# One PSUM bank instead of two for the two heads of a score step

### Which function is being tuned?

```python
qb = to_sub(q)                      # blocks of 128 queries
kk = with_prev(to_sub(k))           # each with its own and the previous block of keys
vv = with_prev(to_sub(v))
s = jnp.einsum('znqhd,znkhd->znhqk', qb, kk).astype(jnp.float32) * (Dh ** -0.5) + bias[None, None]
s = jnp.where(mask[None, :, None], s, -jnp.inf)
lse = jax.nn.logsumexp(s, axis=-1)
p = jnp.exp(s - lse[..., None])
o = jnp.einsum('znhqk,znkhd->znqhd', p.astype(v.dtype), vv)
```

### Which lines change?

A score step takes one misc bank instead of two. Both heads write it, side by side: the first to columns 0 to n\*128, the second to the next n\*128 (n is 1 or 2 key blocks, so 256 or 512 columns in all). A new semaphore, `qk_half`, makes TensorE wait before the second head's matmul until the first head's has ended. The step signals `misc_ready` once, after the second, and VectorE adds the bias of both heads in one instruction over both halves instead of in two.

```diff
         def stage(kind, i, slots):
             def place():
                 if slots is not None:
-                    slots[i] = take("misc", 2 if kind == "attend_qk" else 1)
+                    slots[i] = take("misc")
                 items.append(Item(kind, g=g, i=i, qk=qk, tr=tr, pv=pv))
             return place
...
-        sc_max, exp_done = sem("sc_max"), sem("exp_done")
+        qk_half, sc_max, exp_done = sem("qk_half"), sem("sc_max"), sem("exp_done")
...
                     s = sc[:, i % 2, 0:2 * nk].rearrange("p (h k) -> p h k", h=2)
-                    for h in range(2):
-                        dve.wait_ge(misc_ready, q + h + 1)
-                        dve.tensor_tensor(s[:, h, :], misc(q + h)[:, 0:nk],
-                                          bias2[:, 2 * a + h, :] if g == 2 else bias[:, 2 * a + h, 256 - nk:256], ALU.add)\
-                            .then_inc(left(q + h), 1)
+                    dve.wait_ge(misc_ready, q + 1)
+                    ins = dve.tensor_tensor(s, misc(q)[:, 0:2 * nk].rearrange("p (h k) -> p h k", h=2),
+                                            bias2[:, 2 * a:2 * a + 2, :] if g == 2 else bias[:, 2 * a:2 * a + 2, 256 - nk:256],
+                                            ALU.add)
+                    ins.then_inc(left(q), 1)
                     misc_evacuated(dve, q)
-                    misc_evacuated(dve, q + 1)
...
                     misc_slot(q)
-                    misc_slot(q + 1)
                     for h in range(2):
                         at_ = slice(64 * h, 64 * h + 64)
-                        pe.matmul(misc(q + h)[:, 0:n * P], qk[at_, a, P * sb:P * sb + P],
-                                  qk[at_, 2 + a, P * (sb + 1 - n):P * (sb + 1)], start=True, stop=True).then_inc(misc_ready, 1)
+                        if h:
+
+                            mm.then_inc(qk_half, 1)
+                            pe.wait_ge(qk_half, 16 * g + i + 1)
+                        mm = pe.matmul(misc(q)[:, h * n * P:(h + 1) * n * P], qk[at_, a, P * sb:P * sb + P],
+                                       qk[at_, 2 + a, P * (sb + 1 - n):P * (sb + 1)], start=True, stop=True)
+                    mm.then_inc(misc_ready, 1)
```

### Where does the old version spend its time?

One profiled execution on the slowest core, in us unless ns is written; L12 is line 12 of the kernel. 1 busy time (PEld: TensorE's weight loads), 2 busy tenths in 40 slices (PEclk: granted clock), 3 DMA queues, 4 the chain that ended last, 5 costly groups with the idle time before them and its releaser, 6 DMA issues.

```text
span 2719.4 us, 35656 instructions
## 1 busy us (share of the span) xinstructions
PE 2533.0 (93%) x16005; PEld 2411.7 (89%) x16005; DVE 961.0 (35%) x1556; ACT 571.4 (21%) x722; POOL 528.9 (19%) x175
## 2 busy tenths in 40 slices
PE   7798889688899999999999799997999999999996
PEld 4797778457899999999999799997999999999996
DVE  3465653346422222122224522436422222222226
ACT  3312223422411111111112311032311111111112
POOL 1321001100322211222112423111422211122220
PEclk8899999788999999999999899999999999999998
DMA  8112242563112221122212388310011111111101
GB/s 308 58 59 88 86 130 87 199 207 105 47 63 78 78 93 63 63 94 78 77 64 77 118 284 289 112 56 32 32 47 47 47 47 39 40 47 47 47 32 64
DMA packets 163522, 246.66 MB, mean 91 GB/s; under 512 B 5870, under 2 KB 150676, under 8 KB 162218
## 3 DMA queue, kind: packets, MB, share of 16 engines
q1 hardware_dynamic: 151078, 179.41, 20.1%
q0 software_dynamic: 3872, 60.82, 6.5%
q10 hardware_dynamic: 8420, 4.15, 0.5%
HBM read 225.69 MB, written 62.52 MB: 106 GB/s over the span
## 4 chain that ended last, share of the span: by engine, by line
PE 74%; DVE 3%; DMA 2%; issue 1%; ACT 1%; SPq 0%; DVEq 0%; ACTq 0%
PE ps L1845 67%; PE ps L1882 2%; PE ps L1956 1%; PE ps L1900 1%; DVE nt L1345 1%; DMA scratch_o<-o_rows 1%; DMA cache<-in_cache_b_kv 1%; DMA w_raw<-in_e_w_out 0%; PE ps L2097 0%; DVE h_lo L1371 0%; DVE nt L1354 0%; DVE tmp L1196 0%; PE ps L2086 0%; PE ps L1964 0%; DVE ln_t L1475 0%
## 5 line engine op out<-in xcount | busy, mean ns | idle before, releaser
L1688 POOL TENSOR_TENSOR w_lo<-w_raw,w_hi 128x2048 fp32r<-128x2048 f32 x93 | 435.5, 4683 | 1789.0 <-ACT w_hi L911 1789.0
L1845 PE MATMUL ps<-h_hi,w_hi 128*128 128x352 f32 x3024 | 667.8, 329 | 6.1 <-DVE h_lo L1213 3.4
L1845 PE MATMUL ps<-h_hi,w_lo 128*128 128x352 f32 x3024 | 653.6, 324 | 0.0
L1845 PE MATMUL ps<-h_lo,w_hi 128*128 128x352 f32 x3024 | 653.4, 324 | 0.0
L1845 PEld LDWEIGHTS ps<-h_hi,w_hi 128*128 128x128 f32 x3024 | 511.7, 190 | 27.0 <-issue 22.4
L1845 PEld LDWEIGHTS ps<-h_hi,w_lo 128*128 128x128 f32 x3024 | 520.7, 188 | 0.0
L1845 PEld LDWEIGHTS ps<-h_lo,w_hi 128*128 128x128 f32 x3024 | 516.2, 189 | 0.0
L1206 DVE SCALAR_TENSOR_TENSOR x<-ps,mod,x 128x704 f32<-128x704 f32 x448 | 315.5, 746 | 317.0 <-PE ps L1845 317.0
L1253 DVE TENSOR_TENSOR tmp<-ps,tmp 128x1056 f32<-128x1056 f32 x44 | 55.3, 1257 | 729.7 <-PE ps L1845 729.7
L911 ACT ACTIVATE w_hi<-w_raw 128x2048 fp32r<-128x2048 f32 x93 | 177.7, 1911 | 503.9 <-PE ps L1845 400.4
L1845 PE MATMUL ps<-mid_hi,w_hi 128*128 128x352 f32 x1248 | 274.6, 328 | 8.5 <-DVE acc_s L1207 5.2
(11 more groups left out here) (260 smaller groups left out, 1705.0 us busy)
## 6 DMA issues: line engine op xcount, KB each, us to landing
w_raw<-in_ada_w SPq DMA_DIRECT2D x48, 1024.0 KB, 6.6
w_raw<-in_ffn_w_gate_up SPq DMA_DIRECT2D x44, 1024.0 KB, 5.1
out_kv_sample<-in_cache_b_kv POOLq DMA_DIRECT2D x8, 4088.0 KB, 19.3
w_raw<-in_ffn_w_down SPq DMA_DIRECT2D x22, 1024.0 KB, 5.0
cache<-in_cache_b_kv SPq DMA_DIRECT2D x28, 512.0 KB, 6.2
w_raw<-in_e_w_in SPq DMA_DIRECT2D x11, 1024.0 KB, 5.7
w_raw<-in_o_w_in SPq DMA_DIRECT2D x10, 1024.0 KB, 10.2
out_kv_sample<-in_cache_b_kv POOLq DMA_DIRECT2D x8, 1016.0 KB, 6.4
```

Of the source, the lines that this page charges most:

```text
L1688: pool.tensor_tensor(w_lo[raw_of[u].slot], w_raw[raw_of[u].slot], w_hi[u % 2].bitcast(F32), ALU.subtract)\
L1845: mm = pe.matmul(big(t)[:, b, 0:BLK], wt, xt[:, k, b * BLK:b * BLK + BLK], start=(k == 0 and n == 0), stop=(k == K - 1 and n == 2))
```

### How long did it take before?

| | before |
|---|---|
| median of 3 runs | 2716.7 us (2713.47 to 2721.19) |
| time of the profiled execution | 2721.19 us |
| span in its trace | 2719.4 us |
| TensorE (PE) busy | 2533.0 us, 93% of the span |
| VectorE (DVE) busy | 961.0 us, 35% |
| ScalarE (ACT) busy | 571.4 us, 21% |
| GpSimd (POOL) busy | 528.9 us, 19% |
| chain that ended last | PE 74%, DVE 3%, DMA 2% |

### Did it help?

The kernel now needs 0.59% more time.

The changed kernel takes 2733.6 us (median of 4 runs, 2728.92 to 2735.57), the kernel before 2716.32 us (4 runs); the ratio is 1.0059, 95% interval 1.0043 to 1.0077. It is slower by about 16 us, beyond the range that was forecast.

What follows compares the result with a forecast made beforehand. The prediction took TensorE to bound the kernel through the two attention groups among the projections, held up by short PSUM bank waits. It summed 9.2 + 1 - 8.2, about 2 us less: 2714.5 us, range 2702 to 2727 us.

Steps and rivals of the forecast that it cites:

- 9.2 us of bank waits saved: Score matmuls' waits on token copy (3.5 us), output copy (2.9 us) and unnamed releases (2.8 us), claimed removed.
- 1 us for one addition in place of two: VectorE's single addition per score step saves some 3 us there; about 1 us may return as earlier bank releases.
- 8.2 us for 48 pauses of 0.17 us: Second head's matmul waits for the first in 48 pairs; 0.17 us idle each, nearly all on the path.
- the two ran back to back: Score step before the change: two heads' matmuls taken as running in sequence, the pair occupying 0.70 us.
- the 6.5 us wait at the start of the third group: Wait on the score addition, claimed not gained: expected to move to the next transpose, waiting for the same chain.
- 10.2 us: Claimed gains together: 9.2 us of score matmul waits removed and 1 us from earlier bank releases.
- the 2.8 us released by nothing that the profile names: Score matmuls' waits on unnamed releases, counted among the 9.2 us that one bank per pair would remove.
- The sentence on how it could end slower: Pause between heads nearer a matmul's whole latency, 0.4 us: 48 cost 19 us, less 9.2 gained, so 2726 us.

### Why was the prediction wrong?

It forecast about 2 us less, from 9.2 us of bank waits saved, 1 us for one addition in place of two, and 8.2 us for 48 pauses of 0.17 us. Measured were about 16 us more (ratio 1.0059, interval 1.0043 to 1.0077).

**The step that failed: "the two ran back to back".** The prediction took the 0.70 us of a pair of heads for two matmuls in sequence. They ran at the same time, one reading partitions 0 to 63, the other 64 to 127: before the change two records start within 0.05 us of each other, and afterwards one head alone occupies 0.70 us, as the pair had. With both heads made to read partitions 0 to 63 in the kernel before, and no wait put in, the distance from a pair's start to the next matmul grew from 0.63 to 1.06 us. The Trainium skill, "TensorEngine Tiling (Array Packing)", section "Key Properties", states that different tiles of the array can execute weight loads and matmuls in parallel; the trace agrees, with 0.70 us for a pair and 0.70 us for one head of it. The cue stood in the form of the operation, "64*128": a matmul of 64 rows, whose neighbour had the other 64.

**The main cause of the slowdown: the wait between the two heads.** Put into the kernel before by itself, with two banks and two additions kept, it made the kernel take 2743.0 us against 2719.58 us (ratio 1.0087, interval 1.0071 to 1.0104): by the medians more than the whole change, whose interval it overlaps. From its start to the next matmul, a step (the score matmuls of two heads) of 256 columns per head goes from 0.63 to 1.38 us, one of 128 columns from 0.42 to 0.96 us. There are 22 of the first kind and 26 of the second (88 and 104 records, four each), so an estimated 22 x 0.75 + 26 x 0.54 = 30.5 us more of TensorE's time. The estimate takes all steps at a granted clock of 1.00 (2.4 GHz); five of the narrow ones before ran at 0.50 (1.2 GHz), one of them right after the 6.5 us wait at the start of the third group, and there a step takes 0.73 us before and 1.57 us after the change. The wait costs in two ways, about equal here:

- *Lost overlap.* With both heads on the same half of the array (both reading partitions 0 to 63) and no wait, which stands here for heads that merely follow one another, steps took 1.06 and 0.64 us, and the kernel 2730.12 us (ratio 1.0041, about 11 us). This part grows with the columns: about 0.21 us per 128 fp32 columns of a head.
- *The wait for the end of the first matmul.* From there to the steps with the wait it is 1.38 less 1.06 and 0.96 less 0.64: 0.32 us at either size, so a fixed price at the full clock. In the device time it is 1.0087 less 1.0041, about 12.5 us. The prediction had priced it at 0.17 us, from the idle time shown between two rounds of 32-column matmuls in the sample attention; that gap measures idle weight loading, not the distance by which the next matmul falls back. Even the idle weight loading between the two heads came to 17.1 us over the 48 pairs of the changed kernel, 0.36 us each.

Of the 30.5 us in the steps, some 24 us reached the end. The trace of the kernel with the wait alone has shorter waits elsewhere than the one before, such as 1.5 in place of 2.9 us of the score matmuls on the output copy. This suggests that some of the lost time fell where TensorE would have waited anyway; it was not tested by itself.

**What the prediction had right in kind: one bank saves waits.** At equal step times (both heads reading partitions 0 to 63), one bank with one addition against two banks with two took 2722.93 us against 2730.12 us, by the ratios 0.28% or about 7.6 us, uncertain by some 5 us. The prediction had 10.2 us. That this is near is in part luck: in the trace the score matmul's waits on the token copy (3.5 us) and on the output copy (2.9 us) are gone after the change, but the 2.8 us released by nothing that the profile names, which it counted in too, stayed at 2.7 us, and 3.3 us of shorter waits, which it left out, went as well. The 2.8 us was misread: its two waits, of 1.38 us each, stand before the first steps of the first two groups, which in the kernel's text also wait for the evacuation of a projection. It foresaw that the 6.5 us wait at the start of the third group would only move, and it did: 6.5 + 3.4 us in two waits became 9.5 us in one, of the transposes on the exponential.

**The range.** The sentence on how it could end slower named the right place, a pause nearer the whole latency of a matmul, and gave 2726 us with 0.4 us each; the steps show 0.54 to 0.75 us, because the lost overlap comes on top of 0.32 us. By their own terms the forecast comes to 2714.7 us and this case to 2726.7 us, where 2714.5 and 2726 are stated; nothing hangs on that.

The sum, by device time: +11 us of lost overlap, +12.5 us of waiting for the first head, -7.6 us by one bank and one addition: about +16 us, which is what was measured. Each term is uncertain by 3 to 6 us, so that the sum meets the number this closely is chance; that the wait outweighs the gain is not.

Why the two heads cannot simply share a bank without the wait is not shown by a run here. The Trainium skill, "TensorEngine Tiling (Array Packing)", section "Restrictions and Gotchas", states that different row tiles cannot access the same PSUM bank at the same time and that software must order them.

### What carries over to other kernels?

When a matmul has 64 rows and its neighbour the other 64, look in the trace at whether their records start together before giving them one buffer: the second bank may be what lets them run at once. Putting a wait between two such matmuls costs the overlap, which grows with the columns, and a fixed pause (0.32 us here). Price a pause by the distance between the starts of what stands before and behind it, not by the idle time shown in it, and set that against the waits saved: here 30.5 us in the steps against some 8 us.

### What did the runs show that was not expected?

A 64-row fp32 pair of 256 columns per head takes 0.63 us from start to next matmul on the two halves of the array and 1.06 us on one half, at the same granted clock (1.00, the level of 2.4 GHz); the overlap is worth 0.43 us. The records of overlapping matmuls appear as one group ("x4") with one total, 0.70 us, in which the overlap cannot be seen; a window narrow enough to cut the group shows two starting together.
